# A block of mixer and mixture of experts on 8 cores: first loads, step order, the seam's clearing, and fifteen instead of ten experts' weights cast ahead in DRAM

**Trace summary.** The page is one execution under the profiler, slowest core; times in us unless marked ns, Lnnn a source line. Parts: engine busy times, 40 slices in busy tenths (PEclk is TensorE's granted clock), DMA queues, the critical chain, the costliest instruction groups (busy, mean ns, idle before and its releaser), DMA issues.

```text
span 1515.7 us, 30656 instructions; the slowest of 8 cores (1472.6 to 1515.7 us)
## 1 busy us (share of the span) xinstructions
PE 1131.1 (75%) x10383; PEld 757.8 (50%) x10383; DVE 761.2 (50%) x1518; ACT 767.3 (51%) x1256; POOL 464.3 (31%) x599
## 2 busy tenths in 40 slices
PE   0569898889798878877618358879878879879845
PEld 0447474646556454644316235546645556556511
DVE  0457485757667665764462033434434434434328
ACT  0366666565656546563303044645545545546727
POOL 5032121212213231213154324435434435534100
PEclk9979697969888887977659769989999999999979
DMA  9902344362637384459961979889889889888199
GB/s 156 189 30 43 99 88 108 75 122 62 96 92 120 85 94 102 75 95 166 117 163 34 213 151 227 140 191 231 157 193 202 181 197 183 193 207 155 33 323 330
DMA packets 58615, 216.51 MB, mean 143 GB/s; under 512 B 19862, under 2 KB 20310, under 8 KB 41312
## 3 DMA queue, kind: packets, MB, share of 16 engines
q0 software_dynamic: 34960, 127.01, 50.2%
q1 hardware_dynamic: 23504, 87.53, 17.2%
HBM read 495.72 MB, written 73.16 MB: 375 GB/s over the span
## 4 chain that ended last, share of the span: by engine, by line
PE 42%; DMA 17%; issue 15%; ACT 12%; DVE 11%; POOL 1%; another core or an unknown queue 1%; DVEq 1%; SPq 1%; ACTq 0%; POOLq 0%
DMA xw<-w_exp,widx 11%; PE psum L823 8%; PE psum L1075 6%; PE psum L1057 6%; PE psum L976 4%; PE psum L1039 4%; PE psum L1046 3%; PE psum L1093 2%; DMA ab_s<-dtb 2%; ACT xw L1391 2%; DVE St L1600 2%; DMA w<-Ys_scr 1%; DVE acc L1483 1%; DMA H_scr<-h2b 1%; ACT w L1397 1%
## 5 line engine op out<-in xcount | busy, mean ns | idle before, releaser
L823 PE MATMUL psum<-hT,win 128*128 128x256 bf16 x1792 | 234.3, 292 | 0.0
L1391 ACT CAST xw<-xw 128x2048 bf16<-128x2048 f32 x90 | 167.8, 1897 | 108.2 <-DMA xw<-w_exp,widx 107.8
L823 PEld LDWEIGHTS psum<-hT,win 128*128 128x128 bf16 x1792 | 182.5, 105 | 34.9 <-issue 1.5
L1075 PE MATMUL psum<-xw,xoT 128*128 128x512 bf16 x480 | 122.7, 414 | 72.3 <-ACT xw L1391 72.3
L1764 DVE CAST xw<-xw 128x2048 bf16<-128x2048 f32 x90 | 107.6, 1223 | 89.6 <-DMA xw<-w_exp,widx 89.5
L1057 PE MATMUL psum<-w,hmid 128*96 128x512 bf16 x512 | 118.6, 386 | 7.7 <-DVE hmid L1771 6.3
L1483 DVE SCALAR_TENSOR_TENSOR acc<-raw,dcw_s,acc 128x256 f32<-128x256 f32 x288 | 118.4, 480 | 0.9 <-issue 0.4
L1075 PEld LDWEIGHTS psum<-xw,xoT 128*128 128x128 bf16 x480 | 49.2, 105 | 135.3 <-issue 94.0
L722 POOL DMA_INDIRECT xw<-w_exp,widx x30 | 30.9, 1031 | 221.1 <-ACT osil L1420 126.7
L1039 PE MATMUL psum<-xbT,w 128*128 128x192 bf16 x1024 | 93.6, 252 | 4.8 <-issue 4.8
L1046 PE MATMUL psum<-xbT,w 128*128 128x192 bf16 x1024 | 92.1, 249 | 6.2 <-DMA w<-w_exp 5.7
(11 more groups left out here) (323 smaller groups left out, 2227.8 us busy)
## 6 DMA issues: line engine op xcount, KB each, us to landing
w<-w_exp POOLq DMA_DIRECT2D x66, 1024.0 KB, 15.0
Wb_scr<-w_exp POOLq DMA_DIRECT2D x30, 1024.0 KB, 10.9
w<-Wb_scr SPq DMA_DIRECT2D x30, 1024.0 KB
acc<-x_blk SPq DMA_DIRECT2D x8, 1024.0 KB, 9.0
xt<-x_tok SPq DMA_DIRECT2D x16, 512.0 KB
x_scr<-xt SPq DMA_DIRECT2D x16, 512.0 KB, 2.6
xw<-x_scr SPq DMA_DIRECT2D x16, 512.0 KB
w<-Ys_scr SPq DMA_DIRECT2D x32, 256.0 KB, 7.4
```

What stands on the lines that cost most here:

```text
L823: mm = e.matmul(ps(bk, TB, TB * j), lhsT=win[:, i0 + j, kc, :], rhs=hT[:, kc, :], start=(kc == 0), stop=(kc == 7))
L1075: mm = e.matmul(ps(bk), lhsT=xoT[:, kc, :], rhs=w[:, kc, :], start=(kc == 0), stop=(kc == 7))
L1391: e.copy(out=wov[:, 4096 * c + lo:4096 * c + hi], in_=stage[:, 4096 * c + lo:4096 * c + hi]).then_inc(s_cA, 1)
```

**Old kernel.**

| what | value |
|---|---|
| time, median of 3 runs | 1515.47 us (1509.33 to 1519.0) |
| profiled execution, own time | 1517.23 us |
| its span on the slowest core (core 1) | 1515.7 us |
| spans of the 8 cores | 1472.6 to 1515.7 us |
| busy share of the span: PE, PEld, DVE, ACT, POOL | 75%, 50%, 50%, 51%, 31% |
| DMA bytes of core 1 | 216.51 MB, mean 143 GB/s |

**Task.**

```python
def reference(x, mix_norm_g, w_in, conv_a_w, conv_a_norm_g, dn_conv_w, dn_a_log, dn_dt_bias,
              dn_norm_g, w_out, ffn_norm_g, router_group_w, router_expert_w, w_gate, w_up, w_down,
              final_norm_g):
    ...
        h = rms_norm(x, mix_norm_g[l])
        proj = h @ w_in[l]
        a_h, a_b, a_c, d_q, d_k, d_v, d_z, d_beta, d_alpha = jnp.split(proj, split_idx, axis=-1)
        y_a = short_conv_mixer(a_h, a_b, a_c, conv_a_w[l], conv_a_norm_g[l])
        y_b = gated_deltanet(d_q, d_k, d_v, d_z, d_beta, d_alpha, dn_conv_w[l], dn_a_log[l],
                             dn_dt_bias[l], dn_norm_g[l])
        x = x + jnp.concatenate([y_a, y_b], axis=-1) @ w_out[l]
        h = rms_norm(x, ffn_norm_g[l]).reshape(Bsz * S, D)
        x = x + hier_moe(h, router_group_w[l], router_expert_w[l], w_gate[l], w_up[l], w_down[l]).reshape(Bsz, S, D)
    return rms_norm(x, final_norm_g)
```

**Modification.**

- First loads: the first norm no longer waits for the constants and the small tensors. `ones_b` is cleared first, `g1` is loaded ahead of x with a semaphore of its own, constants are made at step G1, and the router's weights, `g2bc` and the first three `xt` are loaded once the twelfth load of `win` has landed.
- Split steps: several steps of ACT, DVE and POOL are cut in two or three (X into X and Xn, H0 into H0 and H0g, Q into Q, h and c, Z into Zk, Zq and Zv, C.E into O and E, R into R, Re and Rg), and the order lists of all engines are new. The scatters of tokens become a step SC of their own.
- Seam: `xb` and `xo` are cleared by ACT, not DVE; `xw` half by POOL and half by ACT. The list of the extra rows is turned one expert earlier, at expert 0.
- Fifteen experts (2, 4, ..., 30) instead of ten are cast in DRAM in the dense part, six matrices in a block instead of four.

```diff
     "PE": """
-        D-1.W11 B0.n1 B0.b1 B0.kt0 B0.r1 B0.n2 A1.G1 A1.H0 A1.C0 A1.G2 A1.B0 A1.H1 B0.b2 B0.kt1 B0.r2 A1.S0 A1.C1 A1.Q0 B0.n3 A1.B1 B0.b3 A1.Q1 D-1.T00 B0.vt0
-        B0.r3 D-1.T01 B0.n4 B0.b4 B0.vt1 A1.S1 A1.Q2 B0.r4 B0.n5 A1.Q3 B0.r5 D-1.L0 A1.Q4 B0.w0 B0.w1 A1.Q5 D-1.T10 C0.V0 D-1.T11 C0.K0 C0.V1 A1.Z0 C0.K1
-        C0.V2 A1.Z1 C0.K2 A1.KN0 A1.KN1 C0.V3 D-1.L1 C0.K3 C0.E0 B1.bg C0.E1 D-1.RK B1.e0 B1.e1 B1.kk B1.qk D0.W00 D0.W01 A2.X B1.nt D0.W10""",
+        A1.S1 A1.Q2 A1.Q3 B0.r5 A1.Q4 B0.w0 B0.w1 A1.Q5 C0.V0 D-1.T10 A1.Z0 A1.Z1 C0.K0 C0.V1 D-1.T11 C0.K1 C0.V2 C0.K2 C0.V3 A1.KN0 A1.KN1 C0.K3 D-1.L1 C0.E0
+        B1.bg C0.E1 D-1.RK B1.e0 B1.e1 B1.kk D0.W00 D0.W01 D0.W10 B1.qk B1.nt A2.X D0.W11 B1.n1 B1.b1 B1.kt0 B1.r1 B1.n2 B1.b2 A2.G1 A2.H0 A2.C0 A2.G2 A2.B0
+        B1.kt1 A2.H1 B1.r2 B1.n3 B1.b3 A2.S0 A2.C1 B1.vt0 B1.r3 A2.Q0 B1.n4 B1.b4 D0.T00 D0.T01 A2.B1 A2.Q1 B1.vt1 B1.r4 B1.n5 D0.L0""",
...
-PRE_EXPERTS = [n for n in range(NE) if n % 3 == 2]
-CAST_EXPERTS = [n for n in range(NE) if n % 3 != 2]
-LOADS = {n: n // NSLOT + 1 for n in range(NE)}
+PRE_EXPERTS = [n for n in range(NE) if n % 2 == 0 and n]
+CAST_EXPERTS = [n for n in range(NE) if n not in PRE_EXPERTS]
+LOADS = {n: sum(1 for m in range(n % NSLOT, n + 1, NSLOT) if (m in PRE_EXPERTS) == (n in PRE_EXPERTS)) for n in range(NE)}
...
+        e.dma_start(out=g1_s[:], in_=g1).then_inc(d_g, 16)
         e.dma_start(out=xs, in_=x_blk[0]).then_inc(d_x, 16)
-        e.dma_start(out=g1_s[:], in_=g1).then_inc(d_small, 16)
         e.dma_start(out=caw_s[:], in_=caw).then_inc(d_small, 16)
         e.dma_start(out=gA_s[:], in_=gA).then_inc(d_small, 16)
         e.dma_start(out=dcw_s[:], in_=dcw).then_inc(d_small, 16)
         e.dma_start(out=gdn_s[:], in_=gdn).then_inc(d_small, 16)
-        e.dma_start(out=g2c_s[:], in_=g2c).then_inc(d_small, 16)
-        e.dma_start(out=wr_s[:], in_=wr_r).then_inc(d_small, 16)
-        e.dma_start(out=g2bc[:], in_=bass.AP(g2_h, 0, [[0, 128], [1, D]])).then_inc(d_small, 16)
         e.dma_start(out=ab_s[:, 0, :], in_=bass.AP(alog_h, 0, [[0, 128], [1, 4]])).then_inc(d_small, 16)
         e.dma_start(out=ab_s[:, 1, :], in_=bass.AP(dtb_h, 0, [[0, 128], [1, 4]])).then_inc(d_small, 16)
+        e.wait_ge(d_w[11], 16)
+        e.dma_start(out=g2c_s[:], in_=g2c).then_inc(d_late, 16)
+        e.dma_start(out=wr_s[:], in_=wr_r).then_inc(d_late, 16)
+        e.dma_start(out=g2bc[:], in_=bass.AP(g2_h, 0, [[0, 128], [1, D]])).then_inc(d_late, 16)
         for t in range(3):
             e.dma_start(out=xt[:, t, :], in_=x_tok[t * 128:(t + 1) * 128, :]).then_inc(d_xt[t], 16)
-        e.wait_ge(s_kp, 1)
+        e.wait_ge(s_kp, 2)
...
+        e.memset(ones_b[:], 1.0).then_inc(s_kp, 1)
         e.memset(zt[:], EMPTY).then_inc(s_kp, 1)
         e.dma_start(out=wba[:], in_=w_ba).then_inc(d_wba, 16)
         for i in range(14):
...
             e.dma_start(out=wout[:, 2 * i:2 * i + 2, :].rearrange("p a c -> p (a c)"), in_=w_out_r[:, 2 * i:2 * i + 2, :].rearrange("p a c -> p (a c)")).then_inc(d_wo, 16)
         e.memset(ident_f[:], 1.0).then_inc(s_kp, 1)
         e.memset(half_f[:], 1.0).then_inc(s_kp, 1)
-        e.memset(ones_b[:], 1.0).then_inc(s_kp, 1)
...
+            elif st == "D" and n == "SC":
+                for w in range(2):
+                    for t in range(2):
...
-        e.memset(stage, 0.0).then_inc(s_fz, 1)
+        e.memset(xw[:, 0:6144], 0.0).then_inc(s_fz, 1)
         for i in range(4):
             e.wait_ge(d_sc[i], 16 * NB)
         last_token = e.alloc_register("last_token")
...
             e.wait_ge(s_eV, EDONE[EUSE[("OD1", o)]][1])
             e.indirect_dma_start(out=Ys, out_offset=bass.IndirectOffsetOnAxis(ap=sidx[:, 64 + o:65 + o], axis=0), in_=Yx[:, o % 2, :], in_offset=None, bounds_check=last_result, oob_is_err=False).then_inc(d_yo[o % 2], 16)
-        e.wait_ge(s_Td, Td.at(0, "OZ"))
+        e.wait_ge(s_az, 2)
         rows_in(0)
         rows_in(1)
...
             e.indirect_dma_start(out=to_i[:, 64 * r:64 * r + 64], out_offset=None, in_=Tv.rearrange("(a r) o -> a (r o)", r=64), in_offset=bass.IndirectOffsetOnAxis(ap=row_i[0:32, r:r + 1], axis=0)).then_inc(d_to, 16)
         rows_in(2)
         e.wait_ge(s_fz, 1)
+        e.wait_ge(s_az, 3)
         more_weights_in(0)
         rows_in(3)
-        more_rows_in(0)
-        more_rows_in(1)
         for i in range(NE):
             cast = i + NSLOT in CAST_EXPERTS
             if cast:
...
             if cast:
                 e.wait_ge(s_eP, EUSE[("D3", i)] + 1)
                 casting_matrix(e, i + NSLOT, 2)
+            if i == 0:
+                more_rows_in(0)
+                more_rows_in(1)
...
-        e.wait_ge(s_kp, 34)
-        e.wait_ge(s_kd, 11)
-        e.wait_ge(d_wba, 16)
+        e.wait_ge(s_kp, 1)
...
-        e.wait_ge(d_small, 16 * 10)
-        e.activation(out=ab_s[:, 0, :], in_=ab_s[:, 0, :], func=AF.Exp).then_inc(s_kd, 1)
-        e.wait_ge(s_kp, 34)
...
+                elif n == "Xn":
...
+                    if b == 0:
+                        e.wait_ge(s_kp, 34)
+                        e.wait_ge(d_small, 16 * 6)
+                        e.activation(out=ab_s[:, 0, :], in_=ab_s[:, 0, :], func=AF.Exp).then_inc(s_ab, 1)
...
+                elif n == "H0g":
+                    e.wait_ge(s_Ad, Ad.at(b, "AB"))
+                    e.activation(out=t_ab[:], in_=t_ab[:], func=AF.Exp, scale=-1.0).then_inc(s_Aa, 1)
+                    e.wait_ge(s_Aa, Aa.at(b, "EA"))
+                    e.activation(out=t_ab[:], in_=t_ab[:], func=AF.Ln, bias=1.0).then_inc(s_Aa, 1)
...
+        e.activation(out=f2(xb[:].rearrange("p a b c -> p (a b) c")), in_=ident_f[0:RP, 0:1].to_broadcast([RP, NXB * 2 * D]), func=AF.Copy, scale=0.0).then_inc(s_az, 1)
+        e.activation(out=f2(xo[:]), in_=ident_f[:, 0:1].to_broadcast([128, 2 * D]), func=AF.Copy, scale=0.0).then_inc(s_az, 1)
+        e.activation(out=xw[:, 6144:12288], in_=ident_f[:, 0:1].to_broadcast([128, 6144]), func=AF.Copy, scale=0.0).then_inc(s_az, 1)
...
+        def router_weights():
+            e.wait_ge(d_late, 16 * 3)
...
-        e.memset(xb[:], 0.0).then_inc(s_Td, 1)
-        e.memset(xo[:], 0.0).then_inc(s_Td, 1)
```

More of the change, by code:

```diff
@@ L107 @@
+        D0.W01 A2.Xn B1.n1 B1.b1 A2.G1 B1.n2 A2.H0 A2.H0g A2.C0 A2.G2 B1.b2 D0.W11 A2.G3 A2.H1 A2.H1s D0.N0 A2.S0 B1.n3 A2.C1 D0.N1 B1.b3 A2.Q0 D0.T00 B1.n4
+        D0.T01 B1.b4 A2.Q1 A2.Q1s B1.n5 A2.S1 A2.Q2 A2.Q3 B1.w0 B1.w1 B1.bq A2.Q4 C1.V0 A2.Q5 A2.Z0 A2.Z1 A2.Zk C1.K0""",
     "DVE": """
[L108 to L109 removed]
@@ L110 @@
-        D0.W11 A2.G1 B1.kt0""",
+        D-1.L0 A1.c1 B0.r5 A1.c2 A1.c3 A1.c4 C0.K0 A1.c5 C0.K1 D-1.T10 D-1.T11 C0.K2 C0.K3 D-1.L1 D-1.R C0.E0 C0.E1 B1.bg D-1.Rg D-1.RK D0.W00 B1.kk D0.W01
+        B1.qk A2.Xn D0.W10 D0.W11 B1.kt0 A2.G1 A2.G1b A2.H0g A2.C0 B1.r1 A2.M0 A2.B0 A2.G3 B1.kt1 B1.r2 D0.N0 A2.S0 A2.C1 A2.M1 B1.vt0 B1.r3 D0.N1 D0.T00
+        A2.B1 D0.T01 B1.vt1 B1.r4 A2.c0 A2.S1""",
     "POOL": """
-        A1.Q1 D-2.RK A1.Q2 W0.0 A1.Q3 A1.Q4 W0.1 A1.Q5 A1.KN0 A1.KN1 W0.2 B1.e0 B1.e1 A1.Z1 B1.kk A2.B0 A2.Q0 W0.3 A2.B1 B2.bg""",
+        A2.h3 D-1.SC A2.Q4 W0.0 A2.h4 B2.mb A2.Q5 W0.1 A2.h5 A1.Z1 A2.KN0 A2.KN1 W0.2 B2.e0 B2.e1 B2.kk A3.B0 A3.Q0 W0.3 A3.h0 A3.B1 W0.4 A3.Q1 A3.h1 A3.Q2
@@ L122, in in_order @@
     steps = []
-    for i in range(-2, NB + 3):
+    for i in range(-4, NB + 4):
         for word in TURN[engine].split():
@@ L206, in build @@
     s_kp, s_kd, d_small, d_wba, d_z = sem("s_kp"), sem("s_kd"), sem("d_small"), sem("d_wba"), sem("d_z")
-    d_x = sem("d_x")
+    d_x, d_g, d_late, s_ab = sem("d_x"), sem("d_g"), sem("d_late"), sem("s_ab")
     d_w = [sem("d_w%d" % i) for i in range(14)]
@@ L250, in emptied, with b_bank @@
         return s, c.at(tok[1], name)
+    def b_bank(n):
+        return 3 + (Bp.pos.get(n, 1) - 1) % 4
     def sb(st, name, shape, dt):
@@ L617, in pool_program @@
                     e.tensor_copy(out=prod[:, 2 * u:2 * u + 2, 0:2], in_=prod[:, 2 * u:2 * u + 2, TB:TB + 2]).then_inc(s_Ag, 1)
-                elif n[0] == "Q":
+                elif n[0] == "Q" and n != "Q1s":
                     i = int(n[1])
@@ L627, in pool_program @@
                     e.tensor_copy(out=raw[:, sl, :, 0:3], in_=halo[:, 2 * i:2 * i + 2, :]).then_inc(s_Ag, 1)
+                elif n[0] == "h":
+                    i = int(n[1])
+                    sl = i % 2
                     e.wait_ge(s_Aa, Aa.at(b, "QE%d" % i))
@@ L644, in pool_program @@
                     e.tensor_tensor(out=GU[:], in0=u64[:, None, :].to_broadcast([128, 8, 64]), in1=t_g[:, par, :, None].to_broadcast([128, 8, 64]), op=ALU.mult).then_inc(s_Bg, 1)
+                elif n == "mb":
+                    e.wait_ge(s_Ad, Ad.at(b, "G"))
                     if b:
@@ L669, in pool_program @@
                     e.tensor_tensor(out=cumm[:], in0=cumm[:], in1=m_kk[:, t, :], op=ALU.add).then_inc(s_Dg, 1)
-                for t in range(2):
-                    for w in range(2):
+            elif st == "D" and n == "SC":
```

(144 more changed lines are left out.)

24 lines of the change are left out of this document (10 added, 14 removed), and 2 rows, old and new, of the table Aa.

**Outcome.** Run time went up by 0.55%.

| | kernel before | changed kernel |
|---|---|---|
| time, median of 21 runs | 1514.94 us (1507.72 to 1533.08) | 1522.86 us (1515.57 to 1591.7) |
| ratio to before, 95% interval | | 1.0055 (1.003 to 1.0081) |
| span of the slowest core | 1515.7 us (core 1) | 1519.7 us (core 3) |
| DMA MB, mean GB/s | 216.51, 143 | 232.24, 153 |
| time of GpSimd's queue (q0), share of the span | 50.2% | 57.9% |

A forecast was written before the change was run, and what follows sets the result against it. The prediction took the dense blocks as bounded by TensorE together with ScalarE and VectorE. From 1515 us it took 24 (start), 3 (seam) and 42 (sparse part) and added 3 (more casts): 1449 us, range 1420 to 1485 us.

The forecast's parts named there:

- the price of the casts ahead of the experts: Dense part: fifteen more casts, 82 us of DMA time over 700 us with DMA engines half idle, lose 3 us.
- the possibility that the casts delay the scatters and x: Dense part, other side: 8 us on each of 8 blocks, time near 1535 us; slower by over 1%: 0.03.
- the dense blocks as bounded by the engines: Dense part: bounded by TensorE together with ScalarE and VectorE; their new order got no price.
- The start: Before the first projection: norm done about 30 us earlier, projection partly paced by landing weights, 24 us gained.
- The sparse part: Experts: fifteen matrices change queue and the backlog before xw loads is shorter, 42 us gained.
- the 41 us of saved DMA time: Sparse part: fifteen matrices moved from the casting to the plain queue save 15 x 2.7 = 41 us.
- The seam's clearing: Seam: clearing xb holds VectorE 5.18 us ahead of the token lists, mostly hidden behind their load; 3 us gained.

**Why the prediction was wrong.**

The forecast was 1449 us, in a range of 1420 to 1485 us; the changed kernel took 1522.86 us, 0.55% more than the kernel before.

**The main cause.** GpSimd's DMA queue carries both the weight casts and the small scatters of the token lists. The new step order issues the first cast at 196 us instead of 138 us, leaves the DMA engines nearly idle between 80 and 200 us (6.0% and 2.2% of their time on the two queues), and issues twelve of the 45 casts between 670 and 735 us, together with six weight loads; the last cast is issued 19 us ahead of the end of the dense part, where it was 75 us. The scatters of the last two blocks stand behind them, and the token lists, and with them every expert, wait: the seam, the stretch from the last dense step to the first expert, grew from 27.7 to 119.4 us. With the same 45 casts issued two blocks earlier, and nothing else altered, it was 26.9 us, and the kernel took 1446.69 to 1466.42 us in three executions, 4.7% less than the kernel before.

**The step that failed: the price of the casts ahead of the experts.** The prediction counted fifteen more casts as 82 us of DMA time in a dense part where the DMA engines are half idle, and 3 us on the path. Three things were wrong in that:

- It asked whether the DMA engines had room on average, not when the casts are issued and what stands behind them in their queue. It had named the possibility that the casts delay the scatters and x, but spread it over the blocks at 8 us each. For the scatters this is not where it comes: only those of the last two blocks have somebody waiting, and there GpSimd's order list puts the surplus. The profile before showed the pattern in small: GpSimd waited 10.00 us for scatters, one block ahead of the last.
- It took the dense blocks as bounded by the engines, so that slower transfers cost nothing there. When ten experts became fifteen, the dense part grew by 29 us in the old order and by 31 us in the new one (means over six cores, 700.8 to 729.4 and 692.3 to 722.8 us), and ScalarE's wait for the next block of x grew by 31 and 32 us, some 4.5 us for each of seven loads. So the later landing of x accounts for about as much as was lost, in either order, though it was not run apart. On the slowest core, for the kernel before (L1167) and the changed one (L1185), us and times:

```profile
  ACT hT L1167: 4.9, 3
```

```profile
  ACT hT L1185: 53.0, 6
```

- It priced a cast at 5.5 us a MB, taken from the sparse part, where casts land in SBUF. In the dense part they go from DRAM to DRAM. Between 200 and 650 us the casting queue (packets, MB, share of 16 engines) shows 0.363 x 450 / 22.70 = 7.2 us a MB in the kernel before and 0.647 x 450 / 31.72 = 9.2 us in the changed one:

```profile
q0 software_dynamic: 3745, 22.70, 36.3%
```

```profile
q0 software_dynamic: 4991, 31.72, 64.7%
```

  By these prices, as an estimate, thirty casts took 216 us and 45 took 414 us: 198 us more, not 82 us.

The new step order, which the prediction gave no price, made the dense part 7 to 9 us shorter with the same number of casts (the same means); its cost is where it puts the casts. The seam is 27.7 us with ten experts in the old order and 51.8 us with fifteen, 62.2 us with ten in the changed kernel and 119.4 us with fifteen: number and place together cost 92 us, more than the 24 and the 35 us of each alone. Fifteen experts alone, in the kernel before, were about 2% faster than before; all the other parts of the change, with ten experts, also about 2%; together they were 0.55% slower.

**What was right.** The start: the first norm no longer waits for the last small load, and the first projection begins 28.5 us earlier, against 24 us counted. The sparse part: the mechanism held, and only the size was low. An expert fell from 19.4 to 17.1 us and the part from 623.8 to 552.9 us, 71 us against 42 us predicted. The reason for the surplus is that the wait for the extra weights, some 16 us at each third expert, left the steady part of the chain altogether, near the 16.4 us that an expert takes without a wait; the sum had only turned the 41 us of saved DMA time into time. The old order with fifteen experts has it too, 558.6 us. Not all of the 71 us is the number of casts: with ten experts the changed kernel's sparse part is 601.8 us, 22 us under the kernel before, which the prediction had not counted; the other 49 us came with the step from ten to fifteen.

**The seam's clearing.** ScalarE cleared `xb` in 5.32 us from 769.40 us on, and the lists came at 856 us: it was off the path, as were the 3 us that the prediction gave it. With the casts earlier the seam is 25.6 us against 30.6 us before (means over six cores), so 5 us shorter; the two kernels differ there in more than the clearing, whose worth was not run apart (the cast of the token lists alone took 4.04 us before and 0.25 us there), so the 3 us are neither confirmed nor refuted.

**What stays open.** Why a DRAM-to-DRAM cast costs 9.2 us a MB when more of them run, and 7.2 us when fewer do. The share of time that these prices use counts how long packets took; it reaches 108% in the changed kernel at 700 to 720 us, so packets that wait for each other can be a part of it. The Trainium skill ("HBM Reference", section "Specifications (TRN2)") states that two neighbouring cores share one HBM's bandwidth; no run here had a core idle, so none shows whether that is the reason. Nor was it tried whether the casts can be placed so that neither the x of the first blocks nor the last scatters wait for them: two blocks earlier, the dense part grew by another 25 us, with 28 us more of wait for x (means over six cores).

**What to carry to other kernels.**

When work moves into a stretch with idle DMA time, look up in the timeline when each transfer is issued and which small, awaited transfer stands behind it in the same queue: an average busy share says nothing about the last of them. Price a transfer by rows of its own kind and stretch, source and destination included. And where a change has several parts, ask of each pair whether both lean on the same queue at the same time, since here two parts that each gained 2% alone lost all of it together. A load that the engines await in every block, as x here, belongs in the price of added transfers, too.
